# Small VectorE and ScalarE steps moved among the slots of a hybrid attention and DeltaNet layer

## The chip, the cores and the metric

The kernel runs on one core of a Trainium2 chip. The metric is the device time of one launch in microseconds (us). TensorE is called PE here, its weight loads PEld, VectorE DVE, ScalarE ACT, GpSimd POOL and SyncE SP.

## The reference

One inference step through a two-layer decoder trunk, for 256 prompt tokens and 8 sample tokens that share the weights, all in float32:

```python
h = x + 0.5 * swiglu_ffn(rms_norm(x, ffn1_norm), ffn1_w_gate_up, ffn1_w_down)      # D_FF 2816
aq, ak, av, dn_raw, dn_z, dn_b, dn_a, gate_a, gate_d = split_in(rms_norm(h, mix_norm) @ w_in)
q, k = rope(rms_norm(aq), pos), rope(rms_norm(ak), pos)      # 8 heads, 2 kv heads, 64 wide
o_a = sink_attention(q, k, av)                               # window 128, a sink per head
dq, dk, dv = silu(causal_conv4(dn_raw)); dq, dk = l2_norm(dq) * 128 ** -0.5, l2_norm(dk)
o_d, S = gated_delta_rule(dq, dk, dv, g, beta, S0)           # 4 heads, chunked for the prompt
o_d = rms_norm(o_d, dn_out_norm) * silu(dn_z)
h = h + (sigmoid(gate_a) * (o_a @ w_attn_o) + sigmoid(gate_d) * (o_d @ w_dn_o)) @ w_out
y = h + 0.5 * swiglu_ffn(rms_norm(h, ffn2_norm), ffn2_w_gate_up, ffn2_w_down)
```

The outputs are y, the last keys and values, the convolution rows and the new DeltaNet states of both groups.

## The kernel before

All activations lie transposed, 128 features on the partitions and 264 tokens (256 prompt, 8 sample) in the free dimension. The weights stream from HBM in units of 16 tiles of 128x128 (1 MB). ACT rounds each unit to a short form `whi` (L316), DVE makes the rest `wlo` (L321), and each weight tile costs PE three products of 264 columns: `whi` times `xh` (L345), `whi` times `xl` (L346), `wlo` times `xh` (L347). So each layer is first FFN, mixing stage, second FFN, and nearly all of PE's time is these products.

The change lies in the mixing stage. It walks over the 38 column tiles i of `w_in`. Each tile is 24 products into bank i % 2 (`pe_win`); DVE then evacuates the bank (`dve_evac`, L778) and makes half a unit of `wlo` (`split_half`, L321). Everything else of attention and of the delta rule is cut into small steps, and these are hung into numbered slots: slot 2i stands in the middle of tile i's products on PE and ahead of its evacuation on DVE; slot 2i+1 stands behind both. `pe_slot`, `dve_slot`, `act_slot` and `pool_slot` say by hand which step stands in which slot, and inside one slot the order is that of the code. Every engine runs its steps strictly in that order, and semaphores tie them together. A step that is late holds up all that is behind it on its engine.

The steps that the change touches:

- `dve_levels` carries the triangular solve of the delta rule for chunk c: at level lv PE makes Y (L1180), DVE masks it (`dve_Y`, L1188, into `m0Y` for chunk 0), PE makes Z from the mask (L1201; at level 6 L1198), DVE subtracts it (L1213), PE turns the result and ACT copies it (`act_U`, L1221). Chunk 0 runs in slots 39 to 46, chunk 1 in slots 48 to 55.
- `dve_q_squares` (L979) sums squares of the DeltaNet queries that ACT left in `m1TU`; `dve_stats` (L994) follows, POOL takes the power (L1006). The load of chunk 1's inverse blocks into `m1TU` (`act_T_in`, L1167, issued by ACT) waits for these sums; PE needs it for chunk 1's first Y.
- `dve_q_stats` (L1534, L1535) and the sample copies and products of the queries behind it (L1540, L1544), which PE reads for the sample scores (L1559).
- the attention of the prompt in slots 52 to 72: scores, `dve_scores` (L1657 to L1663), `act_exp` (L1669), PE's turn of the probabilities (L1675), `act_probs` (L1682), `pe_pv` (L1688 to L1690), `act_pv` (L1695). Beside it run `act_u1` (L1310) and `act_onorm` (L1339) of the delta rule.
- `pe_rows` (L700) turns the corrections `dstk` (last written at L1815) of the sample states, `act_rows` (L1829) rounds them, `dve_drow` (L1838) spreads them, `pe_outer` (L1874) makes outer products and `dve_state` (L1881) adds them to the states.
- `dve_den` (L1700, L1703, L1705, L1710) adds the sink to the softmax sums, takes the reciprocal and scales the attention output `otok`, which PE turns (`pe_o_turn`, L1720). ACT's part is `act_sink` (L1714).
- `pe_branches` makes the two output projections of the branches, `a` and `d`, for 8 tiles m, `a` into banks 0 and 1. The first waits until DVE has evacuated `w_in` tile 37.

Of the kernel before, what the change touches and what calls it, by code (L numbers as in the profile page):

```python
# [217 lines left out]
def build(nc, stream, xT, params, consts, outs, ins, plan):  # L218

    ctx = ExitStack()  # L220
    with ctx:
# [511 lines left out]
        def bcm(ap, n):  # L733
            return ap.unsqueeze(1).to_broadcast([ap.shape[0], n, ap.shape[1]])
# [242 lines left out]
        def dve_q_squares(L, c):  # L977
            VE.wait_ge(a_dn.sem, a_dn.at(L, "q squares", c))
            VE.tensor_reduce(qss[:, 4 * c:4 * c + 4], hd4(q_squares(c)), AX.X, ALU.add).then_inc(v_dn.sem, v_dn.mark("q sum", c))  # L979
# [8 lines left out]
        def dve_stats(L, grp):  # L988
            o = {"k": 0, "q": 40}[grp]
            if grp == "k":  # L990
                VE.wait_ge(a_dn.sem, a_dn.at(L, "kss", 1, 3))
            else:
                VE.wait_ge(v_dn.sem, v_dn.at(L, "q sum", 1))
            VE.tensor_scalar(st[:, o:o + 8], {"k": kss, "q": qss}[grp][:, :], 1.0, 4 * EPS, ALU.mult,  # L994
                             ALU.add).then_inc(v_dn.sem, v_dn.mark("ss", grp))
# [536 lines left out]
        def dve_q_stats(L):  # L1532
            VE.wait_ge(pe_at.sem, pe_at.at(L, "q stats"))
            VE.tensor_scalar(qvar[:, :], BA_[:, 400:416], 1.0 / HEAD_DIM, EPS, ALU.mult, ALU.add).then_inc(v_at.sem, v_at.mark("qvar"))  # L1534
            VE.tensor_scalar(svar[0:64, :], BA_[0:64, 65:66], 1.0 / HEAD_DIM, EPS, ALU.mult, ALU.add).then_inc(v_at.sem, v_at.mark("svar"))  # L1535

            VE.wait_ge(v_at.sem, v_at.at(L, "rope", 3))
            for kv in range(2):
                half = slice(64 * kv, 64 * kv + 64)
                VE.tensor_copy(qsq[half, 32 * kv:32 * kv + 32].rearrange("p (t b) -> p t b", t=4),  # L1540
                               aq[:, :].rearrange("p (t n) -> p t n", t=4)[half, :, T:N]).then_inc(v_at.sem, v_at.mark("q both", kv))
            for kv in range(2):
                half = slice(64 * kv, 64 * kv + 64)
                VE.tensor_tensor(prod[half, 32 * kv:32 * kv + 32].rearrange("p (t b) -> p t b", t=4),  # L1544
                                 aq[:, :].rearrange("p (t n) -> p t n", t=4)[half, :, T:N], bcm(kT[half, T:N], 4),
                                 ALU.mult).then_inc(v_at.sem, v_at.mark("prod", kv))
# [151 lines left out]
        def dve_den(L):  # L1698
            VE.wait_ge(v_at.sem, v_at.at(L, "nm", 7))
            VE.tensor_tensor(esk[:, :].rearrange("p (b n) -> p b n", b=2), nm[:, :].rearrange("p (b n) -> p b n", b=2),  # L1700
                             bcm(par[:, C_SINK:C_SINK + 8], 2), ALU.add).then_inc(v_at.sem, v_at.mark("esk"))
            VE.wait_ge(a_at.sem, a_at.at(L, "sink"))
            VE.tensor_tensor(den[:, :], den[:, :], esk[:, :], ALU.add).then_inc(v_at.sem, v_at.mark("den"))  # L1703
            VE.wait_ge(v_at.sem, v_at.at(L, "den"))
            VE.reciprocal(rec[:, :], den[:, :]).then_inc(v_at.sem, v_at.mark("rec"))  # L1705
            VE.wait_ge(v_at.sem, v_at.at(L, "rec"))
            VE.wait_ge(a_at.sem, a_at.at(L, "otok", 7))
            for b in range(2):
                o3 = otok[:, 512 * b:512 * b + 512].rearrange("p (n d) -> p n d", d=HEAD_DIM)
                VE.tensor_tensor(o3, o3, bc(rec[:, 8 * b:8 * b + 8], HEAD_DIM), ALU.mult).then_inc(v_at.sem, v_at.mark("on", b))  # L1710
# [211 lines left out]
        def pe_branches(L, m, branch):  # L1922

            u, t0 = U_AD + m // 2, KT * (m % 2)
            if m % 2 == 0 and branch == "a":
                wait_unit(L, u)
            if m == 0 and branch == "a":
                TE.wait_ge(v_at.sem, v_at.at(L, "oal", 2))
                TE.wait_ge(win_free.sem, win_free.at(L, 38))
            if m >= 2:  # L1930
                TE.wait_ge(v_ad.sem, v_ad.at(L, branch, m - 2))
            if m == 0 and branch == "d":
                TE.wait_ge(v_dn.sem, v_dn.at(L, "odl"))
            bank, t1, hi, lo = {"a": (banks[m % 2], t0, oah, oal), "d": (banks[6 + m % 2], t0 + 4, odh, odl)}[branch]
            for t in range(4):
                mm = product(bank[:, 0:N], u % RING, t1 + t, tile_of(hi, t), tile_of(lo, t), t == 0, t == 3)
            if m % 2 and branch == "d":
                mm.then_inc(w_used.sem, 1)
            else:
                mm.then_inc(pe_ad.sem, pe_ad.mark(branch, m))  # L1940
# [45 lines left out]
        def pe_slot(L, s):  # L1986
# [57 lines left out]
                pe_u1(L)  # L2044
            if s == 61:
                pe_o1(L)
            if s == 66:
                pe_rows(L, 0)
            if s == 65:
                pe_oT(L, 0)  # L2050
# [33 lines left out]
        def dve_slot(L, s):  # L2084
# [25 lines left out]
                dve_q_rope(L, 0)  # L2110
            if s == 33:
                dve_qk(L, 0)
            if s == 36:
                dve_q_squares(L, 0)
                dve_q_squares(L, 1)
                dve_stats(L, "q")
            if s == 40:
                dve_q_rope(L, 3)
                dve_q_sq(L)
            if s == 41:  # L2120
                dve_q_stats(L)
            if s == 45:
                dve_s_scores(L)
                dve_q_scale(L)
                dve_q_factor(L)
            if s == 43:
                dve_sample_diag(L)
                dve_silu(L, 2)
            if s == 45:
                dve_z(L)  # L2130
            if s == 46:
# [43 lines left out]
                dve_d_parts(L, 1)  # L2175
            if s == 71:
                dve_onorm_sample(L)
                dve_den(L)
            if s == 73:
                dve_od_sample(L)  # L2180
                dve_oa(L)
# [19 lines left out]
                dve_drow(L, 0)  # L2201
            if s == 69:
                dve_drow(L, 1)
            if s == 70:
                dve_state(L, 0)
            if s == 72:
                dve_o_diag(L)
# [8 lines left out]
        def act_slot(L, s):  # L2216
# [41 lines left out]
                act_u0(L)  # L2258
            if s == 58:
                act_S1(L)  # L2260
            if s == 60:
                act_u1(L)
                act_onorm(L, 0)
            if s == 62:
                act_onorm(L, 1)
            for p in range(4):
                if s == 52 + 5 * p:
                    act_exp(L, 2 * p)
                if s == 53 + 5 * p:
                    act_exp(L, 2 * p + 1)  # L2270
                if s == 54 + 5 * p:
                    act_probs(L, 2 * p)
                if s == 55 + 5 * p:
                    act_pv(L, 2 * p)
                    act_probs(L, 2 * p + 1)
                if s == 56 + 5 * p:
                    act_pv(L, 2 * p + 1)
            if s == 52:
                act_states_in(L, 0)
            if s == 61:  # L2280
                act_states_in(L, 1)
            if s == 66:
                act_s2_out(L)
                act_rows(L, 0)
            if s >= 49 and s % 4 == 1 and (s - 49) // 4 < 7:
                act_gate(L, (s - 49) // 4)
# [14 lines left out]
                act_k_sq(L)  # L2301
            if s == 36:
                act_q_sq(L, 2)
            if s == 71:
                act_sink(L)
            if s == 41:
                act_kv_out(L)
# [408 lines left out]
```

## Time and profile before

| | |
|---|---|
| median of 3 runs | 1254.94 us (1254.18 to 1258.22) |
| profiled execution | 1254.93 us, its span 1253.1 us, so 1.83 us lie around the span |
| PE busy | 1226.5 us, 98% of the span |
| DVE busy | 900.8 us, 72% |
| ACT busy | 584.7 us, 47% |
| POOL busy | 112.6 us, 9% |
| granted PE clock over the span | 0.997 of full speed |

The busy share of PE says how little of its time has no matmul in flight. A matmul's row is longer than the distance to the next matmul's start, because the two overlap; where PE waits, the wait itself is read from the distance of two starts. Layer 0's mixing stage lies at about 230 to 440 us, layer 1's at about 847 to 1058 us; the second repeats the first 617.2 us later, so rows of layer 0 stand for both unless the text says otherwise.

### The profile page before, as it was taken

To read this page: it belongs to the slowest core of one execution; us is meant where nothing else is said; L and a number is where in the kernel's file an instruction comes from. 1 tells how busy PE (TensorE), PEld (TensorE's weight loads), DVE (VectorE), ACT (ScalarE), POOL (GpSimd) and SP (SyncE) were. 2 spreads that over 40 slices of the span, in tenths; PEclk is the share of its full clock that TensorE was granted. 3 is DMA by queue.
4 is the path that set the end of the run, shared out by engine and by line. 5 is a ranking of instruction groups with operands and counts; after the bars stand their busy time and mean duration, and the time that the engine had idled before them with its cause. 6 is when DMAs were issued, how large, how long until landed. Compare 5 with 4: busy or idle time off the path is not lost.

```text
span 1253.1 us, 25509 instructions
## 1 busy us (share of the span) xinstructions
PE 1226.5 (98%) x10110; PEld 1214.8 (97%) x10110; DVE 900.8 (72%) x1591; ACT 584.7 (47%) x821; POOL 112.6 (9%) x201
## 2 busy tenths in 40 slices
PE   6999999999999999999999999999999999999999
PEld 6999999999999999999999999998999999999999
DVE  6777656788769877766567776567876798777755
ACT  5444444643436544444444444445434365444443
POOL 1000001066000000000000001001840000000000
PEclk9999999999999999999999999999999999999999
DMA  7454756544334545455545455554334255545455
GB/s 273 172 201 172 262 202 229 207 129 144 135 114 164 202 169 200 169 186 201 191 160 202 172 196 209 198 204 175 130 127 146 99 187 190 196 171 197 168 201 168
DMA packets 38882, 226.20 MB, mean 181 GB/s; under 512 B 4760, under 2 KB 10208, under 8 KB 13568
## 3 DMA queue, kind: packets, MB, share of 16 engines
q1 hardware_dynamic: 29088, 205.19, 46.6%
q10 hardware_dynamic: 8896, 16.37, 3.8%
q0 software_dynamic: 832, 3.72, 0.9%
q8 instruction: 45, 0.74, 0.2%
q14 instruction: 21, 0.17, 0.0%
HBM read 216.69 MB, written 10.85 MB: 182 GB/s over the span
## 4 chain that ended last, share of the span: by engine, by line
PE 82%; DVE 11%; ACT 3%; DMA 2%; issue 2%; POOL 1%; ACTq 0%; DVEq 0%; SPq 0%; POOLq 0%
PE bank L345 25%; PE bank L346 25%; PE bank L347 25%; DVE wlo L321 3%; DMA raw<-stream 2%; DVE cv L890 1%; ACT whi L316 1%; PE bank L1201 1%; PE bank L1180 1%; DMA x<-xT 0%; PE bank L1765 0%; PE bank L1072 0%; DVE states L1881 0%; DVE gt L778 0%; PE bank L1056 0%
## 5 line engine op out<-in xcount | busy, mean ns | idle before, releaser
L345 PE MATMUL bank<-xh,whi 128*128 128x264 f32 x2016 | 587.5, 291 | 13.0 <-DVE xl L2640 8.8
L346 PE MATMUL bank<-xl,whi 128*128 128x264 f32 x2016 | 573.1, 284 | 0.0
L347 PE MATMUL bank<-xh,wlo 128*128 128x264 f32 x2016 | 572.7, 284 | 0.0
L321 DVE TENSOR_TENSOR wlo<-raw,whi 128x2048 fp32r<-128x2048 f32 (+2 forms) x246 | 435.0, 1774 | 37.3 <-ACT whi L316 35.8
L345 PEld LDWEIGHTS bank<-xh,whi 128*128 128x128 f32 x2016 | 381.9, 189 | 15.0 <-DVE wlo L2633 8.8
L346 PEld LDWEIGHTS bank<-xl,whi 128*128 128x128 f32 x2016 | 382.2, 190 | 0.4
L347 PEld LDWEIGHTS bank<-xh,wlo 128*128 128x128 f32 x2016 | 380.0, 188 | 0.0
L316 ACT CAST whi<-raw 128x2048 fp32r<-128x2048 f32 (+1 forms) x189 | 352.9, 1868 | 28.1 <-PE bank L347 22.3
L345 PE MATMUL bank<-hh,whi 128*128 128x264 f32 x704 | 200.4, 285 | 0.0
L347 PE MATMUL bank<-hh,wlo 128*128 128x264 f32 x704 | 199.8, 284 | 0.0
L346 PE MATMUL bank<-hl,whi 128*128 128x264 f32 x704 | 199.3, 283 | 0.0
L347 PEld LDWEIGHTS bank<-hh,wlo 128*128 128x128 f32 x704 | 132.7, 189 | 0.0
L346 PEld LDWEIGHTS bank<-hl,whi 128*128 128x128 f32 x704 | 132.5, 188 | 0.0
L345 PEld LDWEIGHTS bank<-hh,whi 128*128 128x128 f32 x704 | 132.4, 188 | 0.0
L531 ACT CAST hh<-tbuf 128x264 f32 (+1 forms) x88 | 36.4, 413 | 202.8 <-DVE tbuf L471 202.8
L412 ACT ACTIVATE xh<-x,par 128x264 fp32r<-128x264 f32 x48 | 24.8, 517 | 154.8 <-DVE x L396 154.8
L469 DVE TENSOR_TENSOR gbuf<-tbuf,bank 128x264 f32<-128x264 f32 x88 | 37.8, 429 | 71.5 <-PE bank L347 69.0
L465 DVE SCALAR_TENSOR_TENSOR tbuf<-tbuf,gbuf 128x264 f32<-128x264 f32 x88 | 38.1, 433 | 47.1 <-ACT tbuf L529 47.1
L396 DVE SCALAR_TENSOR_TENSOR x<-bank,x 128x264 f32<-128x264 f32 x48 | 20.7, 430 | 67.7 <-PE bank L347 67.4
L529 ACT ACTIVATE tbuf<-gbuf 128x264 f32<-128x264 f32 x88 | 37.4, 424 | 62.7 <-DVE gbuf L494 62.7
L379 POOL TENSOR_TENSOR rst<-var,mhalf 88x3 f32<-88x3 f32 x6 | 7.3, 1211 | 455.8 <-DVE var L368 455.8
L401 DVE SCALAR_TENSOR_TENSOR xl<-x,par,xh 128x264 fp32r<-128x264 f32 x48 | 23.7, 494 | 28.1 <-ACT xh L412 28.1
(395 smaller groups left out, 1369.9 us busy)
## 6 DMA issues: line engine op xcount, KB each, us to landing
raw<-stream SPq DMA_DIRECT2D x193, 1024.0 KB, 4.8
states<-states ACTq DMA_DIRECT2D x4, 1024.0 KB, 5.1
out_dns<-states ACTq DMA_DIRECT2D x8, 512.0 KB, 2.6
raw<-stream SPq DMA_DIRECT2D x2, 512.0 KB, 6.7
t_dram<-pair POOLq DMA_DIRECT2D x2, 512.0 KB, 5.9
kc<-kct ACTq DMA_DIRECT2D x2, 512.0 KB, 6.0
vc<-vct ACTq DMA_DIRECT2D x2, 512.0 KB, 7.9
m0TU<-t_dram ACTq DMA_DIRECT2D x2, 512.0 KB, 3.8
```

Source lines behind the costliest of these rows:

```text
L316: nc.scalar.copy(slot(whi, r, 0, n), slot(raw, r, 0, n)).then_inc(w_head.sem, 1)
L321: return nc.vector.tensor_tensor(slot(wlo, r, lo, hi), slot(raw, r, lo, hi), slot(whi, r, lo, hi).bitcast(F32), ALU.subtract)
L345: nc.tensor.matmul(out, wh, mh, start=start, stop=False)
L346: nc.tensor.matmul(out, wh, ml, start=False, stop=False)
L347: return nc.tensor.matmul(out, wl, mh, start=False, stop=stop)
L396: nc.vector.scalar_tensor_tensor(out=tile_of(x, m), in0=bank[:, 0:N], scalar=scale, in1=tile_of(x, m), op0=ALU.mult, op1=ALU.add).then_inc ...
L401: nc.vector.scalar_tensor_tensor(out=tile_of(xl, m), in0=tile_of(x, m), scalar=par[:, col + m:col + m + 1], in1=tile_of(xh, m).bitcast(F32 ...
L412: nc.scalar.activation(tile_of(xh, m), tile_of(x, m), ACT.Copy, scale=par[:, col + m:col + m + 1]).then_inc(xh_done.sem, 1)
L465: nc.vector.scalar_tensor_tensor(out=t, in0=t, scalar=1.0, in1=g, op0=ALU.add, op1=ALU.mult).then_inc(glu_a.sem, 1)
L469: nc.vector.tensor_tensor(g, t, banks[2 * j + 1][:, 0:N], ALU.mult).then_inc(glu_free.sem, 1)
L529: nc.scalar.activation(tile_of(tbuf, j), tile_of(gbuf, j), ACT.Tanh, scale=0.5).then_inc(glu_t.sem, 1)
L531: nc.scalar.copy(hh_tile(f), tile_of(tbuf, j)).then_inc(glu_hh.sem, 1)
```

## The change

It moves steps between slots and splits two of them; no instruction is added or taken away on any engine.

- The sums of the query squares with `dve_stats` go from DVE's slot 36 to slot 43, behind the third SiLU (L952).
- The four sample copies and products (`dve_q_pairs`) go from slot 41 to slot 42, behind chunk 0's second mask.
- `dve_den` is cut in three: the sink term (slot 68), sum and reciprocal (`dve_rec`, slot 70, ahead of the first sample states), the scaling (`dve_on`, slot 71 as before). `act_sink` goes from slot 71 to slot 68.
- On ACT, `act_u1` and `act_onorm` stand behind the attention steps of the same slot (60, 62) instead of ahead of them.
- `pe_rows(L, 0)` and `act_rows(L, 0)` go from slot 66 to slot 67, behind the last scores on PE and behind their first exponential on ACT.
- The first `a` product waits for the evacuation of tile 36 (count 37), and the second for that of tile 37 (count 38).

```diff
         def dve_q_stats(L):
...
+        def dve_q_pairs(L):
             VE.wait_ge(v_at.sem, v_at.at(L, "rope", 3))
+            VE.wait_ge(pe_at.sem, pe_at.at(L, "q stats"))
             for kv in range(2):
...
+
+        def dve_rec(L):
+            VE.wait_ge(a_at.sem, a_at.at(L, "exp", 7, 1))
             VE.wait_ge(a_at.sem, a_at.at(L, "sink"))
             VE.tensor_tensor(den[:, :], den[:, :], esk[:, :], ALU.add).then_inc(v_at.sem, v_at.mark("den"))
             VE.wait_ge(v_at.sem, v_at.at(L, "den"))
             VE.reciprocal(rec[:, :], den[:, :]).then_inc(v_at.sem, v_at.mark("rec"))
+
+        def dve_on(L):
             VE.wait_ge(v_at.sem, v_at.at(L, "rec"))
             VE.wait_ge(a_at.sem, a_at.at(L, "otok", 7))
...
             if m == 0 and branch == "a":
                 TE.wait_ge(v_at.sem, v_at.at(L, "oal", 2))
+                TE.wait_ge(win_free.sem, win_free.at(L, 37))
+            if m == 1 and branch == "a":
                 TE.wait_ge(win_free.sem, win_free.at(L, 38))
...
-            if s == 66:
+            if s == 67:
                 pe_rows(L, 0)
...
-            if s == 36:
-                dve_q_squares(L, 0)
-                dve_q_squares(L, 1)
-                dve_stats(L, "q")
...
             if s == 41:
                 dve_q_stats(L)
+            if s == 42:
+                dve_q_pairs(L)
...
             if s == 43:
                 dve_sample_diag(L)
                 dve_silu(L, 2)
+                dve_q_squares(L, 0)
+                dve_q_squares(L, 1)
+                dve_stats(L, "q")
...
             if s == 71:
                 dve_onorm_sample(L)
-                dve_den(L)
+                dve_on(L)
...
+            if s == 68:
+                dve_den(L)
             if s == 70:
+                dve_rec(L)
                 dve_state(L, 0)
...
-            if s == 60:
-                act_u1(L)
-                act_onorm(L, 0)
-            if s == 62:
-                act_onorm(L, 1)
             for p in range(4):
...
+            if s == 60:
+                act_u1(L)
+                act_onorm(L, 0)
+            if s == 62:
+                act_onorm(L, 1)
...
             if s == 66:
                 act_s2_out(L)
+            if s == 67:
                 act_rows(L, 0)
...
-            if s == 71:
+            if s == 68:
                 act_sink(L)
```

The order of the instructions at three places. First DVE in layer 0, from the sums of slot 41 to the evacuation of tile 22. Names are tiles: `qvar`, `svar` and `pair` belong to the attention queries, `m0Y` is the mask's output, `cv` the SiLU, `qss` and `st` the sums of the query squares. Before:

```order
L1534 TENSOR_SCALAR qvar<-bank 128x16
L1535 TENSOR_SCALAR svar<-bank 64x1
L1540 COPY pair<-aq 64x32 x2
L1544 TENSOR_TENSOR pair<-aq,kT 64x32 x2
L1188 TENSOR_TENSOR m0Y<-bank,con 128x256
L778 TENSOR_TENSOR z<-bank,rs 128x264
L1213 TENSOR_TENSOR m0TU<-m0TU,bank 128x4x2x32
L321 TENSOR_TENSOR wlo<-raw,whi 128x1024
L1024 TENSOR_SCALAR dgs<-con,rkq 32x32 x2
L952 SCALAR_TENSOR_TENSOR cv<-gt,cv 128x1056
L778 TENSOR_TENSOR gt<-bank,rs 128x264
```

Now, at the same place:

```order
L1535 TENSOR_SCALAR svar<-bank 64x1
L1188 TENSOR_TENSOR m0Y<-bank,con 128x256
L1542 COPY pair<-aq 64x32 x2
L1546 TENSOR_TENSOR pair<-aq,kT 64x32 x2
L778 TENSOR_TENSOR z<-bank,rs 128x264
L1213 TENSOR_TENSOR m0TU<-m0TU,bank 128x4x2x32
L321 TENSOR_TENSOR wlo<-raw,whi 128x1024
L1024 TENSOR_SCALAR dgs<-con,rkq 32x32 x2
L952 SCALAR_TENSOR_TENSOR cv<-gt,cv 128x1056
L979 TENSOR_REDUCE qss<-m1TU 128x4 x2
L994 TENSOR_SCALAR st<-qss 128x8
L778 TENSOR_TENSOR gt<-bank,rs 128x264
```

The mask has passed the four `pair` instructions, and the three instructions on `qss` and `st`, which stood 20 rows further up, ahead of chunk 0's first mask, have come in behind the SiLU.

Second DVE in layer 0, slots 69 to 71: `drow` is the spread of head 1's corrections, `states` the sample states of head 0, `osv` the sample's output norm, `esk`, `den`, `rec` the softmax sums, `otok` the attention output. Before:

```order
L1838 TENSOR_TENSOR drow_102<-rows_164,con 72x1024
L1881 SCALAR_TENSOR_TENSOR states<-states,abc,bank 128x128 x8
L778 TENSOR_TENSOR gt<-bank,rs 128x264
L321 TENSOR_TENSOR wlo<-raw,whi 128x1024
L1897 TENSOR_SCALAR osv<-bank 32x1
L1700 TENSOR_TENSOR esk<-nm,par 128x16
L1703 TENSOR_TENSOR den<-den,esk 128x16
L1705 RECIPROCAL rec<-den 128x16
L1710 TENSOR_TENSOR otok<-otok,rec 128x512 x2
```

Now:

```order
L1845 TENSOR_TENSOR drow_102<-rows_164,con 72x1024
L1708 TENSOR_TENSOR den<-den,esk 128x16
L1710 RECIPROCAL rec<-den 128x16
L1888 SCALAR_TENSOR_TENSOR states<-states,abc,bank 128x128 x8
L778 TENSOR_TENSOR gt<-bank,rs 128x264
L321 TENSOR_TENSOR wlo<-raw,whi 128x1024
L1904 TENSOR_SCALAR osv<-bank 32x1
L1717 TENSOR_TENSOR otok<-otok,rec 128x512 x2
```

`den` and `rec` have gone ahead of the states, and `esk` stands still further up, ahead of the evacuation of tile 34, so `otok` follows `osv` directly.

Third ACT in layer 0, slots 60 and 61: `m1K` is `act_u1`, `m0TU` the squares of `act_onorm(L, 0)`, `otok` and `smx` the attention's copies. Before:

```order
L316 CAST whi<-raw 128x2048
L1310 ACTIVATE m1K<-bank 128x512
L1339 ACTIVATE m0TU<-m0B 128x4x128
L1695 COPY otok<-bank 128x2x64
L1682 COPY smx<-bank 128x384
```

Now:

```order
L316 CAST whi<-raw 128x2048
L1697 COPY otok<-bank 128x2x64
L1684 COPY smx<-bank 128x384
L1310 ACTIVATE m1K<-bank 128x512
L1339 ACTIVATE m0TU<-m0B 128x4x128
```

The two copies of the attention have passed the two steps of the delta rule.

## Rows read from the trace of the kernel before

**Rows 1.** PE's waits: waiting line <- releaser: total us, times, longest.

```profile
PE bank L1201 <- DVE m0Y L1188: 1.6, 4, 0.6
...
PE bank L345 <- DVE gt L778: 1.2, 2, 0.6
PE bank L1720 <- DVE otok L1710: 1.2, 2, 0.6
...
PE bank L1688 <- ACT smx L1682: 0.5, 2, 0.3
...
PE bank L700 <- DVE dstk L1815: 0.4, 2, 0.2
```

**Rows 2.** Timeline of PE: start, length (us), instruction [idle <- releaser].

```profile
298.51 0.28 PE L346 MATMUL bank<-xl,whi 128*128 128x264 f32 x1
...
298.63 0.28 PE L347 MATMUL bank<-xh,wlo 128*128 128x264 f32 x1
...
299.29 0.88 PE L1201 MATMUL bank<-m0Y,m0TU 128*128 128x64 f32 x6 [0.38 <-DVE m0Y L1188]
```

**Rows 3.** Timeline of DVE from the query sums to the first mask.

```profile
284.06 1.27 DVE L979 TENSOR_REDUCE qss<-m1TU 128x4 f32<-128x512 f32 x2
...
290.06 0.41 DVE L1188 TENSOR_TENSOR m0Y<-bank,con 128x256 f32<-128x256 f32 x1
```

**Rows 4.** Timeline of DVE around the second mask.

```profile
297.60 0.75 DVE L1540 COPY pair<-aq 64x32 f32<-64x32 f32 x2
...
298.81 0.42 DVE L1188 TENSOR_TENSOR m0Y<-bank,con 128x256 f32<-128x256 f32 x1
```

**Rows 5.** Timeline of ACT, slot 60.

```profile
348.85 0.60 ACT L1310 ACTIVATE m1K<-bank 128x512 f32<-128x512 f32 x1 [2.80 <-PE bank L1305]
...
350.01 0.49 ACT L1682 COPY smx<-bank 128x384 f32<-128x384 f32 x1
```

**Rows 6.** Timeline of DVE, slots 68 to 71.

```profile
378.05 0.43 DVE L778 TENSOR_TENSOR gt<-bank,rs 128x264 f32<-128x264 f32 x1 [0.22 <-PE bank L347]
...
385.80 0.15 DVE L1700 TENSOR_TENSOR esk<-nm,par 128x16 f32<-128x16 f32 x1
386.24 0.17 DVE L1703 TENSOR_TENSOR den<-den,esk 128x16 f32<-128x16 f32 x1 [0.28 <-ACT esk L1714]
...
386.73 1.29 DVE L1710 TENSOR_TENSOR otok<-otok,rec 128x512 f32<-128x512 f32 x2
```

**Rows 7.** Timeline of DVE from tile 37's evacuation to the first residual.

```profile
392.14 0.43 DVE L778 TENSOR_TENSOR gt<-bank,rs 128x264 f32<-128x264 f32 x1 [0.88 <-PE bank L347]
...
396.86 0.42 DVE L1946 SCALAR_TENSOR_TENSOR gt<-gt,bank 128x264 f32<-128x264 f32 x1
397.38 0.43 DVE L1952 SCALAR_TENSOR_TENSOR gt<-gt,bank 128x264 f32<-128x264 f32 x1
...
422.43 0.42 DVE L396 SCALAR_TENSOR_TENSOR x<-bank,x 128x264 f32<-128x264 f32 x1
```

**Rows 8.** Timelines of DVE, POOL, ACT and PE around POOL's convolution step.

```profile
290.39 1.22 DVE L321 TENSOR_TENSOR wlo<-raw,whi 128x1024 fp32r<-128x1024 f32 x1
...
290.41 1.36 POOL L1151 TENSOR_TENSOR dinv<-dinv,dtmp 32x63 f32<-32x63 f32 x1
...
299.75 0.25 POOL L925 TENSOR_TENSOR cv<-pa__123,pb__124 128x32 f32<-128x32 f32 x1
...
303.28 0.58 ACT L1221 COPY m0TU<-bank 128x512 f32<-128x512 f32 x1 [0.30 <-PE bank L1072]
...
305.57 1.00 PE L1180 MATMUL bank<-m0TU,m0B 128*128 128x64 f32 x8
```

**Rows 9.** DMA issue row (KB, us to landing); timelines of ACT's queue and PE.

```profile
m1TU<-t_dram ACTq DMA_DIRECT2D x1, 512.0 KB, 5.0
...
304.29 0.39 ACTq L1167 DMA_DIRECT2D m1TU<-t_dram  x1
...
311.77 1.00 PE L1180 MATMUL bank<-m1TU,m1B 128*128 128x64 f32 x8
```

## The prediction

> **What bounds the kernel now.** I read the table of busy shares first: PE has a matmul in flight for nearly the whole span, so only a moment in which PE waits can be won, and a step moved on another engine counts only through such a moment. The next view is therefore PE's list of waits, by waiting line and releaser. Five of its entries are places that the change touches [rows 1]: PE waits for the solve's masks (four times, two in each layer), for the last gate evacuation ahead of the first branch product, for the scaled attention output, for a copy of probabilities, and for the corrections of the sample states. The printed idle time is not the whole loss. A product's row lasts 0.28 us, but the next product starts 0.12 us behind its start; so where the list says 0.38 us, the start of the mask's consumer comes 0.66 us after the start of the product ahead of it, and 0.54 us of that are lost [rows 2]. Each wait so costs its idle time plus 0.28 - 0.12 = 0.16 us. For the five entries, over both layers:
>
> - masks: 1.6 + 4 x 0.16 = 2.24 us
> - branch product: 1.2 + 2 x 0.16 = 1.52 us
> - attention output: 1.52 us
> - probabilities: 0.5 + 0.32 = 0.82 us
> - corrections: 0.4 + 0.32 = 0.72 us
>
> Together 6.8 us: more than that the change cannot give. The third view, the timelines of DVE, ACT and POOL around each place, tells what is left of each.
>
> **The change part by part.** The profiled execution took 1254.93 us, the median of the runs 1254.94, so the sum may start from either.
>
> *Query sums from slot 36 to 43.* DVE's timeline prints no idle time between the sums and chunk 0's first mask, nine rows on [rows 3]: the mask is late only because DVE is busy. Without the 1.27 us of the two sums everything behind them moves up by that much, and the largest mask wait is 0.6 + 0.16. The first mask's wait goes wholly, in both layers. The sums themselves land behind the SiLU, where DVE waits for PE's product of tile 22; I cost them at nothing there. What depends on them is POOL's power for the query norm and the load of chunk 1's inverse blocks, for which see the rivals.
>
> *Four sample instructions behind the second mask.* They take 0.75 us for the copies and, up to the mask's start, 298.81 - 297.60 = 1.21 us in all [rows 4]. The wait behind them is 0.54 us [rows 2], so it goes too. Their reader on PE comes behind the mask's consumer and so at least 0.88 us later, and the evacuation behind them starts when it did, since the two have only changed places. Both mask terms: 2.24 us won.
>
> *ACT's steps in slots 60 and 62.* ACT stands idle for 2.80 us until PE hands over `m1K`, and the copy of probabilities, for which PE waits, comes only behind it at 350.01 [rows 5]. Its own input is older, so in the new order it fits into the idle time, and the two delta steps start as before, because they wait for PE. The second square now comes behind an exponential; DVE reads it only behind two score tiles and an evacuation, so I cost that at nothing. 0.82 us won.
>
> *Corrections from slot 66 to 67.* DVE gets a whole tile of time for them, so the wait of 0.72 us goes. The rounding copy on ACT now stands behind an exponential, and DVE spreads it behind the scores as before; I take no new wait. Bounds: nothing lost, or the whole 0.72 lost again.
>
> *Softmax sums.* In slot 71 DVE now goes from the sample's norm straight to the scaling: it stands where `esk` stood, at 385.80 instead of 386.73, 0.93 us earlier [rows 6]. But DVE is busy without a break from the evacuation at 378.05, and sum and reciprocal now stand on that stretch ahead of the states: 386.73 - 386.24 = 0.49 us with their own waits, of which the last, for the reciprocal, doesn't hold the states, so I take 0.4. The sink term is free: it fits into the 0.22 us of idle time ahead of that evacuation [rows 6]. Left are 0.93 - 0.4 = 0.53 of the 0.76 us in each layer, 1.06 us in both; PE keeps a wait of some 0.2 us there. The states are 0.4 us later and PE's next outer product may wait a little for them, but PE then waits less for the scaling: DVE sets the time of that either way.
>
> *First branch product.* PE no longer waits 0.76 us for tile 37's evacuation. But from that evacuation on DVE has no idle time up to the first residual at 422.43, and PE reuses the residual's bank for its third output tile [rows 7]. PE comes 0.76 us earlier into a stretch whose end DVE sets, and waits there instead. DVE itself gains where it waits for PE: the first `d` product is taken at 397.38, 0.10 us after the instruction ahead has ended (396.86 + 0.42), while DVE else starts an instruction 0.08 us before the end of the last (the mask of [rows 3] ends at 290.47, `wlo` starts at 290.39 [rows 8]). So 0.18 us in each layer, 0.36 us in both. Bounds: nothing, or all of 1.52.
>
> *What POOL takes back.* POOL's convolution step ends at 300.00 [rows 8] and releases, over a Tanh on ACT and a weight cast, ACT's copy of the turned matrix, which PE reads at level 6. The copy ends at 303.86, and PE comes at 305.57, so there are 1.7 us to spare. Two things eat them. PE now comes about 1.2 us earlier by the two masks, at 304.4, while ACT, whose work ahead hangs on POOL, can begin the copy only 0.30 us earlier and ends it at 303.56: 0.8 us are left. And a POOL instruction that starts just behind the start of a `wlo` subtraction lasts 1.36 us, until that one ends [rows 8], where the convolution step alone takes 0.25. That subtraction now begins soon after 298.9 (PE's Z ended at 300.17 [rows 2], less 1.2), so it meets the convolution step, which it used to follow. Held for 1.0 us, the chain is 0.2 us late for PE. I take 0.2 us in layer 0 and, since layer 1's masks waited less and PE comes less early, nothing there. Bounds: nothing, or 1.1 us more for each further POOL instruction that is caught.
>
> The Trainium skill's page "SBUF — State Buffer" says under "Who interferes with whom" that a VectorE instruction with two inputs in SBUF and a GpSimd instruction that reads SBUF exclude each other, the second one blocking wholly until the first is done, and that a reduction on trn2 never contends. The trace agrees on the first (1.36 us against 0.25); no run here shows the second. By that rule the convolution step is certain to be held if it comes second, as in my sum; without the hold the sum would be 5.2 instead of 5.0 us.
>
> Sum: 2.24 + 0.82 + 0.72 + 1.06 + 0.36 - 0.20 = 5.0 us, and 1254.93 - 5.0 = 1249.9 us.
>
> **The rivals.**
>
> *The branch product's gain holds.* If PE's lead at the output tiles is not taken back, both layers give 1.16 us more: 1248.8 us. Against it stands DVE's unbroken timeline up to 422.43.
>
> *The attention output is no earlier.* If den and rec cost DVE as much as they save (the states then hold up the outer product and with it PE, and the scaling starts no earlier), 1.06 us are missing: 1251.0 us. For it speaks that DVE is saturated there; against it that the round trip over ACT, 0.28 us of idle time [rows 6], disappears in any case.
>
> *POOL late.* The solve on POOL is not tied to PE's lead, and `wlo` falls on other of its instructions than before. If one more is caught in each layer, 1.1 us each, all in layer 0 and 0.9 in layer 1, 2.0 us are given back at level 6: 1251.9 us, no change that can be told. For it: 1.36 us is a row, and the margin on PE is below 1 us. Against it: the number of `wlo` subtractions beside the solve stays the same.
>
> *Slower: chunk 1's inverse blocks.* Their load now waits for sums that stand behind the SiLU. It was issued at 304.29 and landed 5.0 us later, at 309.3; PE wants it at 311.77 [rows 9], now about 1.2 earlier, 310.6. If POOL's step is held to 301.0, the Tanh, the SiLU and the 1.27 us of the sums put their end near 304.6 (an estimate), so the landing near 309.6: a margin of 1.0 us. Beyond it each microsecond costs PE one in each layer: with the load 3.5 us later than that nothing is left of the gain, and with 5.4 us (1.0 + (5.0 + 3.8) / 2) the time is 1258.7 us. Nothing in the rows asks for so much.
>
> **How the numbers follow.** My forecast, 1249.0 to 1250.9 us, has a chance of 0.66; the branch gain 0.07; the attention output no earlier 0.08; POOL late 0.15; the blocks late 0.04. A measurement of this kernel can tell about 0.3%, 3.8 us, from no change, so the border to faster lies at 1251.2. Faster: 0.66 + 0.07 and half of the 0.08, 0.77. Same: POOL late and the other half, 0.19. Slower 0.04. The range runs from the branch gain with a little more, 1248.6, to POOL late, 1251.9; it leaves out the late blocks and half of POOL late.
>
> **What the new profile would show.** PE's list has no entry for `m0Y` on L1201, for the probabilities or for the corrections, or only tenths; the entry for `otok` falls to some 0.1 us each; that for the gate ahead of the first branch product is gone, and a similar time comes back as waits at the output projection's third tile or its first products. POOL's convolution step of layer 0 lasts over 1 us. Wrong would be the forecast if PE waits for ACT's copy of the turned matrix at level 6 by more than 0.5 us, for `m1TU`, or for the sample states at the outer product.

## The result, and the profile after

The changed kernel took 1248.96 us (median of 5 runs, 1247.0 to 1249.48), before took 1256.02 (5 runs, 1254.18 to 1258.22). The ratio is 0.9932, 95% interval [0.9904, 0.9960], so 8.5 us less than before, 5.0 to 12.0. Forecast were 5.0. Counted from the 1254.94 us from which the forecast starts, the ratio gives 1246.4 us, below the forecast's low end of 1248.6; the 1248.96 us themselves lie above that end only because before took 1256.02 us beside them. The two profiled executions differ by less than the ratio says: 1254.93 and 1249.48 us, 5.45 us. The text below asks for both numbers.

PE's list of waits in the changed kernel, to be held beside [rows 1]:

```profile
PE bank L345 <- DVE xl L2654: 8.8, 1, 8.8
PE bank L1421 <- ACT gt L1414: 3.5, 2, 1.7
PE bank L345 <- DVE craw L778: 2.5, 2, 1.7
PE bank L345 <- DVE wlo L321: 1.5, 1, 1.5
PE bank L362 <- DVE acc L2668: 1.2, 1, 1.2
PE bank L1496 <- DVE st L1000: 0.9, 2, 0.5
PE bank L385 <- POOL rst L379: 0.4, 1, 0.4
```

All five entries that the change was about are gone, the one for `otok` too, of which the prediction left some 0.1 us each. What remains stood in the list before.

PE's timeline in layer 0, at the places of the terms (start, length, instruction):

```profile
289.55 0.28 PE L347 MATMUL bank<-xh,wlo 128*128 128x264 f32 x1
289.67 1.00 PE L1201 MATMUL bank<-m0Y,m0TU 128*128 128x64 f32 x8
...
297.66 0.28 PE L347 MATMUL bank<-xh,wlo 128*128 128x264 f32 x1
297.78 1.00 PE L1201 MATMUL bank<-m0Y,m0TU 128*128 128x64 f32 x8
...
303.82 0.28 PE L347 MATMUL bank<-xh,wlo 128*128 128x264 f32 x1
303.98 0.88 PE L1180 MATMUL bank<-m0TU,m0B 128*128 128x64 f32 x6
...
382.49 0.63 PE L1881 MATMUL bank<-drow,rows 72*128 72x512 f32 x2
384.43 1.26 PE L1727 MATMUL bank<-con,otok 128*128 128x128 f32 x8
...
419.66 0.28 PE L347 MATMUL bank<-mixh,wlo 128*128 128x264 f32 x1
420.02 0.36 PE L345 MATMUL bank<-mixh,whi 128*128 128x264 f32 x1
```

The consumers of chunk 0's two masks start 0.12 us behind the last product (at 289.67 and 297.78), the distance of two products; for the second mask it was 0.66 [rows 2]. At level 6 the distance is 0.16: the copy of the turned matrix is 0.04 us late. At 420.02 PE stands 0.36 us behind its last product: that is the output tile behind the first residual, one of the places where the branch product's gain is taken back.

DVE's timeline, layer 0:

```profile
288.18 0.41 DVE L1188 TENSOR_TENSOR m0Y<-bank,con 128x256 f32<-128x256 f32 x1
...
302.86 1.27 DVE L979 TENSOR_REDUCE qss<-m1TU 128x4 f32<-128x512 f32 x2
...
375.21 0.17 DVE L1702 TENSOR_TENSOR esk<-nm,par 128x16 f32<-128x16 f32 x1
375.66 0.43 DVE L778 TENSOR_TENSOR gt<-bank,rs 128x264 f32<-128x264 f32 x1 [0.28 <-PE bank L347]
...
379.81 0.16 DVE L1708 TENSOR_TENSOR den<-den,esk 128x16 f32<-128x16 f32 x1
380.00 0.25 DVE L1710 RECIPROCAL rec<-den 128x16 f32<-128x16 f32 x1
380.18 2.06 DVE L1888 SCALAR_TENSOR_TENSOR states<-states,abc,bank 128x128 f32<-128x128 f32 x8
...
383.63 0.14 DVE L1904 TENSOR_SCALAR osv<-bank 32x1 f32<-32x1 f32 x1
383.70 1.27 DVE L1717 TENSOR_TENSOR otok<-otok,rec 128x512 f32<-128x512 f32 x2
385.41 0.23 DVE L1912 TENSOR_SCALAR dgs<-con,osr 32x32 f32<-32x32 f32 x1 [0.44 <-POOL osr L1908]
...
419.45 0.43 DVE L396 SCALAR_TENSOR_TENSOR x<-bank,x 128x264 f32<-128x264 f32 x1
```

Compared with [rows 6]: the scaling follows `osv` directly and stands 3.03 us earlier, at a place where PE has gained 2.3 us; sum and reciprocal cost the states 380.18 - 379.81 = 0.37 us (0.4 in the sum); the sink term fits ahead of an evacuation that still waits for PE. Late next is `dgs`, for which DVE waits 0.44 us.

VectorE, GpSimd and ScalarE around the convolution step, against [rows 8]:

```profile
299.15 1.22 DVE L321 TENSOR_TENSOR wlo<-raw,whi 128x1024 fp32r<-128x1024 f32 x1
...
299.17 1.32 POOL L925 TENSOR_TENSOR cv<-pa__123,pb__124 128x32 f32<-128x32 f32 x1
...
303.38 0.54 POOL L1553 TENSOR_TENSOR srst<-svar,mhalf 64x1 f32<-64x1 f32 x1
...
303.35 0.58 ACT L1221 COPY m0TU<-bank 128x512 f32<-128x512 f32 x1
```

As forecast the step is held by the `wlo` subtraction, which starts 0.02 us ahead of it: 1.32 us where it took 0.25. `srst` lies wholly inside the two sums at 302.86 and takes 0.54 us; in before, where it began beside the SiLU (L952), it took 0.96. The Trainium skill's page "SBUF — State Buffer", "Who interferes with whom", also says that a reduction never contends on trn2, with which the 0.54 us agree.

### The profile page after: what moved, and what is told of

It is laid out like the page before. It is cut to its first block, busy times and chain, and to the rows that moved or that the text cites. A ratio compares the mean times of both kernels' runs of the same rounds, so it can differ in the third digit from the quotient of the medians.

```text
span 1247.6 us, 25513 instructions
## 1 busy us (share of the span) xinstructions
PE 1225.9 (98%) x10110; PEld 1214.9 (97%) x10110; DVE 900.0 (72%) x1591; ACT 584.3 (47%) x821; POOL 116.8 (9%) x201
## 4 chain that ended last, share of the span: by engine, by line
PE 88%; DVE 5%; ACT 3%; DMA 2%; issue 1%; POOL 0%; ACTq 0%; DVEq 0%; SPq 0%; POOLq 0%
PE bank L345 27%; PE bank L346 26%; PE bank L347 26%; DVE wlo L321 2%; ACT whi L316 2%; DMA raw<-stream 2%; DVE cv L890 1%; PE bank L1180 1%; PE bank L1772 1%; PE bank L1072 1%; PE bank L1201 1%; DMA x<-xT 1%; PE bank L1677 0%; PE bank L1496 0%; PE bank L1233 0%
```

## The experiments

Two readings serve for all of them. *Starts:* every weight product stands in every kernel in the same order, so the start of one in a kernel less its start in before tells what has been won up to there, without the scatter of the runs. *Equal clock:* each run has its span and its mean granted PE clock. One straight line through all runs, with a level for each kernel, gives 1.13 us for each 0.001 of the clock; a single run lies 0.84 us beside it. The difference of two levels is what a kernel gains at equal clock, to about 0.5 us.

**The kernels themselves.** No edit.

> The kernel before against itself, to see how far its runs scatter and what its clock does. Theory S (scatter): the sizes read from the two profiles, 5.5 us, are the whole change, and what the ratio of the timed runs has above that, 8.5 - 5.5 = 3 us, is scatter of the runs, part of it from stretches of some 3.3 us in which PE has 1.2 GHz behind long waits (each costs about 1.7 us, and some runs have fewer). Then the ratio here is within 0.998 and 1.002, and single runs differ by 2 to 4 us, those with clock 1.000 at the low end. Rival G (gain the profiles don't show): the runs of one kernel agree within 1 us, and the 3 us belong to the change.

> The changed kernel once more. Theory S: the ratio comes out nearer to the profiles, 0.9940 to 0.9965 (4.4 to 7.5 us), and the profiled run 5.5 us below that of before if both have the same number of stretches at 1.2 GHz, 1.7 us more or less for each that one has and the other not. Rival G: 0.993 again, 8.5 us, with a narrow interval.

| kernel | runs | ratio to before | mean clock, before's | at equal clock, us |
|---|---|---|---|---|
| before against itself | 12 | 1.0003 [0.9986, 1.0021] | 0.9958, 0.9957 | +0.1 |
| changed, again | 8 | 0.9948 [0.9931, 0.9966] | 0.9971, 0.9957 | -5.2 |

Rival G fell: the 12 runs of one kernel lie between 1252.8 and 1263.2 us, the two with clock 0.999 lowest, and the second ratio is smaller than the first. The scatter is larger than theory S said, 10 us for its 2 to 4, and its 5.5 us for the whole change fell short too, as the runs further down show. Where the clock goes shows in the windows (start:end, length, then busy time and instructions of PE, PEld, DVE, ACT and POOL, PEclk, DMA share, GB/s). Behind the wait for the squares of the keys, the changed kernel as first profiled and the second run of the mask moves alone:

```profile
250.00:253.00 3.00, 1.49 (x11) 1.07 (x9) 2.93 (x9) 0.24 (x1) 0.00 (x0) 1.00 0.15 63
...
255.00:258.00 3.00, 3.00 (x16) 3.00 (x15) 1.07 (x3) 0.60 (x3) 2.82 (x6) 0.50 0.83 311
```

```profile
250.00:253.00 3.00, 1.26 (x10) 0.84 (x8) 2.96 (x8) 0.55 (x2) 0.00 (x0) 1.00 0.06 22
...
255.00:258.00 3.00, 3.00 (x27) 3.00 (x27) 2.09 (x4) 0.29 (x3) 2.53 (x6) 1.00 0.82 329
```

The same wait, once with PE at half its clock behind it (0.50, 1.2 GHz; 16 products in 3 us) and once not (27). The stretch costs 1.5 to 1.7 us by the starts. It comes in some executions and not in others: of the changed kernel's six profiles, four have it at this place and two (again3, again5) don't.

**The mask moves alone**, twice (`dve_q_pairs` as in the diff above):

```diff
-            if s == 36:
-                dve_q_squares(L, 0)
...
+            if s == 42:
+                dve_q_pairs(L)
```

> Before, with the query sums in slot 43 and the sample copies in slot 42 alone. The prediction's term: 2.24 us less 0.20 for the POOL step, 2.0 us, so about 1252.9 us; PE's list has no entry for m0Y. Rival (the term was too small: each wait costs more than its idle time plus 0.16 us): 2.9 us, 1252.0 us. The difference is read from the starts of the weight products ahead of and behind the solve in the two profiles, since the timed runs scatter by more.

> Before with the two moves for the masks alone, a second time. First time: 2.0 us at equal clock (the term was 2.04), mean clock 0.9975 against 0.9957 of before. Theory C1: again above before by 0.001 to 0.003. Rival N: no difference of the clock, so 2 us in all.

0.9969 [0.9949, 0.9988] and 0.9974 [0.9950, 0.9999]; at equal clock -1.6 and -2.2 us. By the starts the first mask wins 0.84 us in layer 0 and 0.53 in layer 1, the second 0.66 in each, and 0.46 come back in each layer at level 6, where the list now has

```profile
PE bank L1180 <- ACT m0TU L1221: 0.4, 2, 0.2
```

Net 1.8 us: near the forecast's 2.04, but from a larger gain (2.7 for 2.24) and a larger loss (0.9 for 0.2), two errors that nearly cancel. The rival is refuted as a net result.

**The softmax split alone** (`dve_den`, `dve_rec`, `dve_on`, `act_sink`):

```diff
+            if s == 68:
+                dve_den(L)
             if s == 70:
+                dve_rec(L)
                 dve_state(L, 0)
```

> Before, with the softmax sums cut in three and moved, and the ScalarE sink step, alone. The prediction's term: 0.53 us in each layer, PE keeping some 0.2 us of wait for otok, 1253.8 us. Rival 1: the wait goes wholly, 0.76 us in each layer, 1253.4 us, because den and rec cost the states less than 0.4 us. Rival 2: no gain, the outer product waits for the states instead. Read from the starts of the weight products around 380 to 392 us.

1.0003 [0.9983, 1.0023], at equal clock -0.8. The entry for `otok` is gone, and by the starts 0.40 us are won in each layer: 0.8 for 1.06. So the wait went wholly, as in rival 1, but not all of it was won. This profile shows what a stretch does: one of nearly 7 us at 1.2 GHz from 322 us on, in chunk 1's solve, costs it 3.1 us by the starts, and the profiled run was 1256.3 us.

**The branch product alone, and ScalarE's order with the corrections alone:**

```diff
+                TE.wait_ge(win_free.sem, win_free.at(L, 37))
+            if m == 1 and branch == "a":
                 TE.wait_ge(win_free.sem, win_free.at(L, 38))
```

```diff
-            if s == 66:
+            if s == 67:
                 pe_rows(L, 0)
```

> Before, with the first branch product's wait for the evacuation of tile 36 alone. The prediction's term: 0.36 us over both layers at equal granted clock, since VectorE takes the rest back up to the first residual: the first output product is 0.76 us earlier in each layer, the second FFN 0.18. Rival: the gain holds, 1.52 us. Rival: nothing holds, 0. The mean clock of the runs as that of before, 0.996, if the waits of the solve are what the stretches hang on.

> Before, with the two other ScalarE steps behind the attention's in slots 60 and 62 and the corrections in slot 67, alone. The prediction's terms: 0.82 + 0.72 = 1.54 us at equal granted clock. Rival: the corrections' wait comes back elsewhere (for their rounding or their spread), 0.8 us. The changed kernel's profile against that of before has 0.40 us for the probabilities and 0.3 to 0.5 us for the corrections in layer 0, 1.4 to 1.8 over both layers, so a sum near the term is expected. The mean clock as that of before, 0.996, if the stretches hang on the solve's waits.

The branch product: 0.9984 [0.9960, 1.0007], at equal clock -0.3. By the starts 0.79 us are won at the first product in each layer, and 0.22 and 0.19 are left in the second FFN: 0.41 for 0.36, and the rival with 1.52 falls. The other: 0.9979 [0.9957, 1.0000], at equal clock -1.5 for 1.54; by the starts 0.53 us for the probabilities and 0.37 for the corrections in each layer, 1.8 in both.

**The changed kernel without the mask moves, and again with them:**

> The changed kernel with the two moves for the masks undone: the query sums back in slot 36, the sample copies in slot 41. By the prediction's terms it lies 0.82 + 0.72 + 1.06 + 0.36 = 2.96 us below before at equal clock. Theory C1 (the stretches hang on the waits for the masks): its mean clock is that of before, within 0.0005. Rival C2 (they hang on the other waits just as well): its clock lies above that of before as that of the whole change does. Rival N: all clocks alike.

> The changed kernel a third time. At equal granted clock it was 5.3 to 5.5 us below before in the runs so far, and its mean clock 0.9971 where that of before was 0.9957 in the same call; 0.001 of the clock goes with some 1.1 us. Theory C (the change also takes away stretches at 1.2 GHz): the mean clock lies again 0.001 to 0.003 above that of before in this call, and the timed difference is 6.5 to 8.5 us. Rival N (the clock differs by chance): no difference of the mean clock beyond 0.0005, and 5 to 6 us.

Without the mask moves: 0.9974 [0.9953, 0.9994], at equal clock -3.0 for the forecast's 2.96, mean clock 0.9958 beside 0.9956 of before; the list has the masks back:

```profile
PE bank L1201 <- DVE m0Y L1188: 1.8, 4, 0.6
```

With them: 0.9944 [0.9923, 0.9964], at equal clock -5.6, clock 0.9966. The clocks of these runs don't tell C1 from N: the mask moves alone had 0.0018 (to 0.0017 either way) and 0.0011 (0.0023) more than before, this one 0.0001 (0.0020), the branch product 0.0018 (0.0017).

**Longer waits, and more runs of the changed kernel.** In before, the query sums are made twice (dose1) or four times (dose2):

```diff
+            for r in range(3):
+                VE.tensor_reduce(qss[:, 4 * c:4 * c + 4], hd4(q_squares(c)), AX.X, ALU.add).then_inc(v_dn.sem, v_dn.mark("q again", c, r))
+                VE.wait_ge(v_dn.sem, v_dn.at(L, "q again", c, r))
```

> Before, with the two query sums in slot 36 made twice over: 1.3 us more of VectorE's time ahead of chunk 0's first mask, so that PE's wait for it grows from 0.5 to some 1.8 us in each layer. At equal granted clock 2.6 us above before. Theory C (waits of PE bring stretches at 1.2 GHz behind them): the mean clock falls by 0.001 or more below that of before in this call, and the timed difference is 3.7 us or more. Rival N (the stretches come regardless of such waits): mean clock within 0.0007 of before, 2.6 us.

> As the run before with the sums made four times over: 3.8 us more, PE's wait some 4.4 us in each layer, 7.6 us above before at equal clock. Theory C: the mean clock lower by 0.002 or more than that of before, and stretches right behind the masks in the profile. Rival N: no change of the clock.

> The changed kernel, for more runs. So far its mean clock lay 0.0014 and 0.0010 above that of before in two calls, each with an uncertainty of 0.0014. Theory C: again 0.0010 to 0.0015 above, a timed difference of 6.5 to 7 us, of which 5.3 at equal clock. Rival N: no difference of the clock, 5.3 us.

> The same as the run before, so that the two together tell a difference of 0.001 in the mean clock.

| kernel | runs | ratio to before | clock less before's (0.9953) | at equal clock, us |
|---|---|---|---|---|
| dose1 | 12 | 1.0025 [1.0004, 1.0045] | -0.0012, to 0.0020 either way | +2.1 |
| dose2 | 6 | 1.0099 [1.0061, 1.0137] | -0.0062, to 0.0034 | +5.5 |
| again3 | 10 | 0.9945 [0.9927, 0.9963] | +0.0024, to 0.0013 | -4.8 |
| again4 | 10 | 0.9945 [0.9926, 0.9964] | +0.0012, to 0.0015 | -5.3 |

The large dose settles that a long wait lowers the clock: its spans are 12.4 us longer in the mean, and only 5.5 of that are there at equal clock (7.6 were expected, and 2.6 for the small dose's 2.1). Its wait fell on the statistics of the attention queries ahead of the mask; PE's timeline and windows there:

```profile
290.40 1.84 PE L1528 MATMUL bank<-con,gt 128*128 128x2 f32 x8 [3.03 <-ACT gt L1491]
...
292.47 0.42 PE L346 MATMUL bank<-xl,whi 128*128 128x264 f32 x1
292.69 0.42 PE L347 MATMUL bank<-xh,wlo 128*128 128x264 f32 x1
```

```profile
284.00:288.00 4.00, 3.37 (x29) 3.23 (x28) 3.83 (x7) 0.13 (x1) 3.14 (x12) 1.00 0.86 304
288.00:292.00 4.00, 1.60 (x8) 1.63 (x8) 3.86 (x8) 0.42 (x1) 3.37 (x9) 0.69 0.03 14
292.00:296.00 4.00, 4.00 (x20) 4.00 (x20) 3.35 (x8) 2.06 (x2) 3.40 (x7) 0.50 0.02 4
```

Behind 3.03 us of idle time the products stand 0.22 us apart instead of 0.12. The small dose's loss of clock lies within its uncertainty. The two repeats of the changed kernel have more clock than before, the first clearly, the second within its uncertainty.

**Taking PE's longest wait in the mixing stage away.** ScalarE squares the keys (L1414) ahead of the write of the A blocks (ksq), also with the turn of the keys a slot later (ksq2), also with chunk 0's solve a slot later (ksq2lev), or in layer 1 alone (ksq_l1), all on the changed kernel:

```diff
+            if s == 22:
+                act_k_sq(L)
             for c in range(2):
                 if s == (22, 32)[c]:
                     act_A_out(L, c)
...
-            if s == 22:
-                act_k_sq(L)
```

> The changed kernel with one more step moved: ScalarE squares the attention keys ahead of the write of the A blocks in slot 22 instead of behind it. In the profile of the changed kernel PE waits 1.7 us for these squares in each layer, and behind that wait lies a stretch of 3 us at 1.2 GHz. Theory: the wait goes (1.75 + 0.16 us in each layer) and with it the stretch; but PE then stands some 1.2 us at the turn of the keys, which waits for VectorE's rope. So at equal granted clock 1.4 us less than the changed kernel, and the granted clock 0.999 or 1.000 in most runs, where the changed kernel had 0.997 in most. Rival: the stretches come at other places as often, and the mean clock stays near 0.997.

> As the run before, and PE turns the keys in slot 26 instead of slot 25, in the middle of the next tile. Theory: no new wait, so 3.5 + 0.3 us less than the changed kernel at equal clock, about 1245.5 us, and the granted clock near 1.000. Rival: VectorE, which is busy without a break there, sets the time of the next bank, and PE waits for it instead: 1 to 2 us less.

> The version with the squares of the keys ahead of the A blocks and the turn of the keys in slot 26, and chunk 0's solve on PE one slot later (40 to 47). Without the shift PE waited 3.1 us in layer 0 for the load of chunk 0's inverse blocks, which hangs on GpSimd's solve and not on PE, and runs spread from 1244 to 1262 us. Theory: a slot is half a tile, 1.5 us, so the wait falls to some 1.6 us and the runs end 1.5 us earlier, if nothing of chunk 0 is read too early behind it. Rival: whatever is won ahead of the solve is waited for again, since POOL's chain sets the time: then 3 us of wait remain.

> The changed kernel with the squares of the keys ahead of the A blocks in layer 1 alone. With both layers moved, the load of chunk 0's inverse blocks took 7.0 us in layer 0 instead of 3.7 and PE waited 3.1 us for it; in layer 1 it took 3.7 and nobody waited. Theory: PE's wait of 1.7 us in layer 1 goes, some 0.3 us come back at the turn of the keys and 0.5 at the solve, so 1.0 us less than the changed kernel at equal clock, and the stretch at 1.2 GHz behind that wait, 1.5 us where it comes, goes too: 1 to 2.5 us less in the timed runs, 1247 us. Rival: the load of layer 1's blocks is late in some runs as in layer 0, and runs of 1250 us and more come as often as with the other version.

> The changed kernel beside it on the same chip, for the comparison: 1249.2 us, mean clock 0.997.

The ratios to before are 0.9953 [0.9919, 0.9987], 0.9963 [0.9926, 1.0000], 0.9977 [0.9959, 0.9995] and 0.9942 [0.9922, 0.9963]; the changed kernel run beside the last one had 0.9942 [0.9923, 0.9961]. None beats it: the mean spans of ksq_l1 and of the changed kernel beside it differ by 0.1 us, to 2.5 either way. At equal clock ksq_l1 is 0.6 us below the changed kernel, for 1.0 expected; ksq and ksq2 are level with it (4.9 and 5.2 us below before), and ksq2lev is 2.9 us above it. The wait for the squares went where the step was moved, but in the first two PE then stood in layer 0 for the load of chunk 0's inverse blocks, which GpSimd's solve writes. PE's list in ksq, and the tile's landing time there in layer 0:

```profile
PE bank L1180 <- DMA m0TU<-t_dram: 3.2, 1, 3.2
```

```profile
DMA to landing us min/median/max: 7.0/7.0/7.0
```

The changed kernel has 3.7 us for the same load. Its issue, in the changed kernel (again) and in ksq:

```profile
281.44 0.37 ACTq L1167 DMA_DIRECT2D m0TU<-t_dram  x1
```

```profile
280.04 0.37 ACTq L1167 DMA_DIRECT2D m0TU<-t_dram  x1
```

So GpSimd's solve did not hold it up: the load was issued 1.4 us earlier, and with 3.7 us it would have landed at 283.7, about when PE came for it. What PE waited for is the longer landing. Behind that wait PE ran at 1.2 GHz in this profile, the runs spread from 1244.6 to 1261.8 us, and the mean clock was 0.9947: not the theory's 0.999, and below the rival's 0.997, but before had 0.9945 beside it. With the solve a slot later (ksq2lev) the wait came back inside the solve, behind GpSimd's convolution step:

```profile
PE bank L1072 <- DVE m0TU L1213: 6.4, 2, 4.1
```

```profile
302.57 1.26 DVE L952 SCALAR_TENSOR_TENSOR cv<-gt,cv 128x1056 f32<-128x1056 f32 x1 [4.89 <-ACT gt L934]
```

```profile
301.46 1.08 ACT L934 ACTIVATE gt<-cv 128x1056 f32<-128x1056 f32 x1 [7.45 <-POOL cv L925]
```

VectorE's subtraction (L1213) stands behind this SiLU and the query sums there, and starts at 305.13.

## Why the prediction was right in its steps and wrong in its size

By the starts, the changed kernel as first profiled against before, won in layer 0 and layer 1:

| term | forecast, both layers | layer 0 | layer 1 | sum |
|---|---|---|---|---|
| masks | 2.24 | 0.84 + 0.66 | 0.53 + 0.65 | 2.68 |
| given back at level 6 | -0.20 | -0.14 | -0.14 | -0.28 |
| probabilities | 0.82 | 0.53 | 0.54 | 1.07 |
| corrections | 0.72 | 0.37 | 0.36 | 0.73 |
| attention output | 1.06 | 0.49 - 0.10 | 0.49 - 0.08 | 0.80 |
| branch product | 0.36 | 0.78 - 0.56 | 0.78 - 0.59 | 0.41 |
| sum | 5.0 | 2.87 | 2.54 | 5.41 |

*Masks and probabilities* were undersized: each of these waits cost about 0.11 us more than idle time plus 0.16. The rows show where. Behind the wait the group's second product starts 0.16 us after its first, and without a wait 0.06, so its first three products, the second mask's in before and now, are over in

```profile
299.29 0.55 PE L1201 MATMUL bank<-m0Y,m0TU 128*128 128x64 f32 x3 [0.38 <-DVE m0Y L1188]
```

```profile
297.78 0.44 PE L1201 MATMUL bank<-m0Y,m0TU 128*128 128x64 f32 x3
```

The prediction priced the wait up to the group's start alone. (It also took 300.17 for the end of this group; the row in [rows 2] counts 6 of its 8 products, and the last ends at 300.40.) *Level 6* gave back 0.28 us here and 0.9 with the masks alone, in both layers, not in layer 0 only. Which of two GpSimd instructions is held by `wlo` decides: 0.14 us go in a layer where it is the convolution step itself, and 0.46 where it is the product ahead of it (L922: 1.11 to 1.31 us for 0.26), and it varies from execution to execution of one kernel. It is the rival "POOL late" at less than half its price. *Corrections:* as forecast. *Attention output:* the rival that it is no earlier is refuted. The wait vanished, 0.76 us, but in each layer 0.1 us went at the outer product, which `den` and `rec` make later, and 0.27 at the product behind `dgs`: 0.40 us were won, in the whole change as in the part alone, for 0.53. DVE and GpSimd together set that place, where the sum had DVE alone. *Branch product:* as forecast in size, and the rival that the gain holds is refuted. It is taken back in three places and not at the third output tile alone: in layer 0 PE's lead over before falls from 3.63 us to 3.40 behind the first `d` product, 3.18 at the first output product and 2.99 behind the first residual. *Inverse blocks of chunk 1:* no wait for `m1TU` in any list of the changed kernel.

At equal clock the changed kernel gained 4.8 to 5.6 us in its five repeats; the parts gained 1.9 (masks) and 3.0 (all the rest), the pair of profiles 5.4. The forecast of 5.0 is confirmed as the gain at one clock; 5.2 is taken for it below. Part of that closeness is luck: masks and probabilities won 0.7 us more than their terms, attention output and level 6 together 0.34 less.

The step that failed is the one that set this sum against the timed runs: "The profiled execution took 1254.93 us, the median of the runs 1254.94, so the sum may start from either." It took one execution's clock for that of both kernels, and put a change of the clock at nothing without a reason. Over 41 later runs of the changed kernel and 103 of before beside them, the mean span is 6.9 us shorter (6.2 to 7.7), and the mean granted clock 0.0015 higher (0.0008 to 0.0022), worth 1.7 us. So the missing term is the clock, +1.7 us beside 5.2. What the first ratio has above that, 8.5 for 6.9, lies within its own interval; the five later ratios are 0.9942 to 0.9948. With the range's low end at 6.3 us of gain, that term alone carries the time just out of it.

That waits of PE of some 3 us lower the mean clock is shown by dose2; ksq's profile has one such case, but its mean clock is no lower than that of before beside it. That the change's own waits, of 0.2 to 0.6 us, do so is not shown. No part alone shows it: the largest differences, 0.0018 for the masks and for the branch product, barely pass their uncertainty of 0.0017, and the masks' repeat has 0.0011. And in both profiles of before (the one of [rows 1] and null) PE has its full clock, 1.00 in the windows, in the 4 us behind each of the five waits in both layers, as also behind 1.39 us in dose1's. In the mixing stages of these two profiles the stretches at 1.2 GHz lie elsewhere, just behind longer waits, which the change leaves in place; in the profile of [rows 1] the clock is 0.77 from 232 to 236 us and 0.80 from 870 to 874, and PE's rows there are:

```profile
232.65 0.39 PE L345 MATMUL bank<-xh,whi 128*128 128x264 f32 x1 [1.80 <-DVE craw L778]
...
870.88 0.74 PE L1421 MATMUL bank<-con,gt 128*128 128x2 f32 x6 [1.75 <-ACT gt L1414]
```

So why the changed kernel has more clock, and which part brings it, stays open.

## What to carry to other kernels

A wait on the bounding engine is priced from the distance of starts, and terms found that way add up to a few tenths, also when each part runs alone. Before such a sum is compared with timed runs, look at the spread of the clock over many runs of the same kernel: it can add a term of its own (1.7 us here), and one profile doesn't show its size. And a wait that is taken away can come back further on, at a load (ksq) or at the end of another engine's chain (ksq2lev).

## What was not expected of the hardware

The same wait of 1.7 us is followed by 3 us at 1.2 GHz in one execution and by none in another of the same kernel. And the same load of 512 KB landed 3.7 us after its issue in one kernel and 7.0 us in another, which issued it 1.4 us earlier. How busy the DMA engines were doesn't tell the two apart: 61% over the 3.7 us and 66% over the 7.0. The cause stays open. Last, the first two products of the masks' and the probabilities' groups start 0.16 us apart behind a wait and 0.06 without one.
